# Moving four pieces of a transformer block kernel: the bias split, the norm products, the embedding products and the order of the gate products

## The chip, the cores and the metric

The kernel runs on one core of a Trainium2 chip. The metric is the device time of one launch in microseconds (us); several runs of one kernel are compared by their median, and one further run is profiled. The engines are TensorE (PE, with its weight loads shown apart as PEld), VectorE (DVE), ScalarE (ACT), GpSimd (POOL) and SyncE (SP), which issues all the DMAs of this kernel.

## The reference

One encoder layer on 256 tokens of width 1024, in float32. Cut to what matters here:

```
a = rms_norm(h, g_mix);  proj = a @ w_in                 # 3072 columns: q, k, v and three hyena parts
attn_out = diff_attention(rope(q), rope(k), v, ...)      # 4 heads, two softmax maps each
h_fwd, h_bwd = hyena_filters(...)                        # three layers of sin(freq * (h @ w + b))
z = bidir_long_conv(hv * hx1, h_fwd, h_bwd, hyena_d) * hx0
hyena_out = rms_norm(z by 8 groups, hyena_gn)
h = h + concatenate([attn_out, hyena_out]) @ w_out
h = h + moe_ffn(rms_norm(h, g_ffn), router, 32 experts, top 4, w_gate, w_up, w_down and biases)
e = rms_norm(p @ w_ple, g_ple)                           # the per-layer embedding, 256 -> 1024
gate = sigmoid(h @ w_ple_gate + b_ple_gate)
out = rms_norm(h + gate * e, g_final)
```

Three weight matrices of 4 MB for each of 32 experts make some 400 MB that has to come from HBM.

## The kernel before

The work is written out by hand, one instruction stream for each engine, with semaphores between them: `pe.wait_ge(s["x"], n)` holds everything behind it on that engine until semaphore x has reached n. Nothing reorders the streams, so the order in the code is the order on the engine. The 256 tokens are two tiles of 128 rows (`i` is 0 or 1), and an output of 1024 columns is two halves of 512, so that four banks of PSUM hold the four pieces `n` of a result, tile `n // 2`, half `n % 2`.

The front part has these stages. The input norm and its transposes (PE L708) fill `aT`. `project(n)` makes the twelve pieces of the input projection (PE L643 and L649); between them stand the three filter layers `flt_layer(n)` (PE L621 and L624), whose arguments DVE reduces in `flt_arg(n)` (L1143 to L1148), before ACT takes the sine (L417). `project(2)` and what follows stand behind `flt_layer(1)` on PE. GpSimd splits the two expert bias matrices, of 32 rows and 2048 columns, into three bfloat16 parts that stand below each other in `bias3` (three casts, L386, two subtractions, L390); the inputs lie in ring slot 7, where GpSimd later writes `fsum` and `fdif` (L396, L397). `bias3` is first read by `open_biases()`, behind the routing. `kr` is counted by DVE when the rotated keys are written; DVE's next large work is `decayed(0)` (L1191), which reads PSUM and one tile.

Behind the attention and the long convolution, `out_proj(n, ks)` adds the products of the row blocks `ks` to output piece `n` (PE L818). The blocks 0 to 3 come from the attention (`mixa` counts them), the blocks 4 to 7 from the hyena part (`mixh`). Two norm products, `hyena_norm(n)` (PE L812), wait for the squares `sqh` that ACT makes (L525); ACT's square root (L528) and DVE's reciprocals (L1287) and scalings (L1289) follow, and then `mixh`. `turn_h(i)` transposes tile i of the residual for the router (L782), DVE copies it (L1303), `logits(i)` is its product (L840), and DVE's `choose(i)` picks the experts. `ple(n)` is a piece of the embedding product, two matmuls (L862), which depends on nothing but two early loads. `positions()` (L869 to L873) needs both `choose`s; DVE then makes `sel`, and `gather()` (L934) needs `sel` and the last of four subtractions on GpSimd (`rest`, L411). The experts' blocks follow in a loop: gather, gate and up products (L962, L978), down products (L989, L998), scatter (L944).

SP starts the loads of the expert weights, 2 MB pieces in a ring of nine slots, each behind a wait for the product that frees its slot (`used`) and for an earlier load. Expert 1's first three pieces wait for `mix` 4, the end of the output projection (L309); the others (L309, then L351) wait for `used`, counts of the expert products.

The tail: a last scatter, DVE adds the sums to the residual (L1473), `turn_h2(i)` transposes tile i (PE L1102), ACT and DVE copy it to `hT` (L595, L1476), and four gate products of eight matmuls each (L1121) use it. ACT squares the embedding rows (L599) behind its copies of both tiles, and DVE scales them (L1483) behind its own. For each gate piece DVE and ACT then do bias, sigmoid, product and sum (from L1490), and behind pieces 1 and 3 the final norm of a tile.

Of the kernel before, what the change touches and what calls it, by code (L numbers as in the profile page):

```python
# [22 lines left out]
P = 128  # L23
D = 1024
S = 256
TI = S // P
KD = D // P
# [46 lines left out]
def build(nc, a, out):  # L74
    with ExitStack() as ctx:
# [15 lines left out]
        wple = sb("wple", [P, 2, D])  # L91
        pt = sb("pt", [P, 2, S])
# [77 lines left out]
        hT = place(4096, 2048).rearrange("p (k t) -> p k t", k=KD)  # L170
# [79 lines left out]
        s = {n: sem("s_" + n) for n in names}  # L250
# [122 lines left out]
        def _(pool):  # L373
# [8 lines left out]
            pool.wait_ge(s["aTv"], 4)  # L382
# [232 lines left out]
        def _(pe):  # L615
# [211 lines left out]
            out_proj(0, (0, 1))  # L827
            out_proj(1, (0, 1))
            hyena_norm(0)
            hyena_norm(1)  # L830
            out_proj(2, (0, 1))
            out_proj(3, (0, 1))
# [4 lines left out]
            def logits(i):  # L837
                pe.wait_ge(s["tTs"], 2 * i + 2)
                for k in range(KD):
                    m = pe.matmul(ps[2 * i][:, 0:NE], tokT[i][:, k], rw[:, k], start=k == 0, stop=k == KD - 1)  # L840
                m.then_inc(s["lgt"], 1)

# [12 lines left out]

            turn_h(1)
            logits(1)

            def ple(n):

                for k in range(2):
                    m = pe.matmul(ps[(1, 3, 4, 5)[n]][:], pt[:, k, P * (n // 2):P * (n // 2) + P],  # L862
                                  wple[:, k, 512 * (n % 2):512 * (n % 2) + 512], start=k == 0, stop=k == 1)
                m.then_inc(s["eraw"], 1)
# [137 lines left out]
            pe.wait_ge(d_ple, 32)  # L1002
            for n in range(4):
                ple(n)
# [105 lines left out]
            turn_h2(1)  # L1110
            pe.wait_ge(d_wpg, 32)
            for i in range(TI):
                pe.wait_ge(s["h2Ts"], i + 1)
                pe.wait_ge(s["h2Tv"], i + 1)
            for t in range(3):
                with pe.If(turn_ == t):
                    wpg = tail_places(t)
                    for n in range(4):
                        i, hh = n // 2, n % 2
                        for k in range(KD):  # L1120
                            m = pe.matmul(ps[n][:], hT[:, k, P * i:P * i + P],  # L1121
                                          wpg[k // 4][:, k % 4, 512 * hh:512 * hh + 512],
                                          start=k == 0, stop=k == KD - 1)
                        m.then_inc(s["gate"], 1)
# [473 lines left out]
```

## Time and profile before

| | |
|---|---|
| three runs | 1183.66, 1177.83 and 1183.41 us, median 1183.41 |
| the profiled execution | 1184.54 us, of which the profile's span is 1182.7 |
| PE busy in the span | 959.5 us (81%) |
| DVE, ACT, POOL busy | 260.6, 257.9 and 30.8 us |
| DMA | 420.65 MB, mean 356 GB/s |
| mean granted TensorE clock | 0.933 of full speed |

Times in the profile count from the span's start. A float32 matmul stands in the profile as two records on PE, so eight matmuls are x16 there; the transposes stand as one record each. An idle time in square brackets is that of the engine just before the row, with what ended it.

### The profile page before, as it was taken

What the parts mean: (1) busy time and instruction counts of PE and PEld (TensorE: products, weight loads), DVE (VectorE), ACT (ScalarE), POOL (GpSimd) and SP (SyncE); (2) the same over time, 40 slices, a digit from 0 to 9 for tenths busy, and PEclk for the clock granted to TensorE, in tenths of its full rate; (3) what the DMA queues carried; (4) which work ended last, traced back from release to release, by engine and by line L of the source; (5) the groups of instructions that cost most, each with busy time, mean ns of one, the idle gap of its engine ahead of it and who ended that gap; (6) DMA issues with size and microseconds to landing.
All of it is one profiled execution on the core that took longest, in us unless ns stands there. A gap on an engine that the chain in (4) does not pass through costs nothing.

```text
span 1182.7 us, 19324 instructions
## 1 busy us (share of the span) xinstructions
PE 959.5 (81%) x6682; PEld 426.4 (36%) x6683; DVE 260.6 (22%) x573; ACT 257.9 (22%) x393; POOL 30.8 (3%) x18
## 2 busy tenths in 40 slices
PE   6799999988898688989976766686666668998686
PEld 5557645423333233333322222232222223343232
DVE  3532674301121111211211111111111111111133
ACT  2113323112222111221221111111111111222133
POOL 2201002000000000000000000000000000000000
PEclk9899998999999899999997787899978889999989
DMA  9852344149999999999999999999999999999950
GB/s 328 304 212 78 137 164 175 52 182 423 430 388 431 428 429 428 428 429 372 425 429 431 426 428 431 426 428 431 426 428 431 426 428 432 426 428 432 426 234 36
DMA packets 40603, 420.65 MB, mean 356 GB/s; under 512 B 4935, under 2 KB 6248, under 8 KB 16776
## 3 DMA queue, kind: packets, MB, share of 16 engines
q1 hardware_dynamic: 40584, 420.38, 85.2%
q8 instruction: 14, 0.23, 0.1%
q14 instruction: 5, 0.04, 0.0%
HBM read 419.31 MB, written 1.05 MB: 355 GB/s over the span
## 4 chain that ended last, share of the span: by engine, by line
DMA 45%; PE 45%; DVE 4%; issue 3%; ACT 1%; SPq 0%; DVEq 0%; ACTq 0%
DMA ring<-in_w_up 45%; PE bank L962 9%; PE bank L978 5%; PE bank L998 5%; PE bank L649 5%; PE bank L944 3%; PE bank L989 2%; PE bank L934 2%; PE bank L1121 2%; PE bank L818 2%; PE bank L643 1%; PE bank L862 1%; DVE work L1147 1%; PE bank L698 1%; DVE work L1271 1%
## 5 line engine op out<-in xcount | busy, mean ns | idle before, releaser
L978 PE MATMUL bank<-ring,work 128*32 128x512 f32 x1600 | 226.4, 722 | 111.1 <-DMA ring<-in_w_up 109.7
L962 PE MATMUL bank<-ring,work 128*64 128x512 f32 x704 | 157.8, 600 | 13.5 <-DMA ring<-in_w_up 5.8
L978 PEld LDWEIGHTS bank<-ring,work 128*32 128x32 f32 x1600 | 63.5, 129 | 257.8 <-issue 257.0
L1458 DVE TENSOR_SCALAR work<-bank 64x512 f32<-64x512 f32 x25 | 17.1, 683 | 453.5 <-PE bank L978 453.5
L944 PE MATMUL bank<-work 64*128 64x512 f32 x288 | 73.6, 628 | 26.1 <-issue 26.0
L989 PE MATMUL bank<-ring,work 128*32 128x512 f32 x800 | 91.0, 595 | 3.4 <-issue 2.9
L962 PEld LDWEIGHTS bank<-ring,work 128*64 128x64 f32 x704 | 50.4, 138 | 113.2 <-issue 91.9
L582 ACT ACTIVATE work<-work 64x512 f32<-64x512 f32 x25 | 15.8, 631 | 331.3 <-DVE work L1459 331.3
L998 PE MATMUL bank<-ring,work 128*64 128x512 f32 x352 | 78.0, 595 | 8.0 <-issue 8.0
L649 PE MATMUL bank<-ring 128*128 128x256 f32 x320 | 74.3, 392 | 1.0 <-DVE ring L1157 1.0
L934 PE MATMUL bank<-small,work 128*128 128x64 bf16 x1776 | 71.5, 198 | 0.6 <-DVE small L1351 0.6
L934 PEld LDWEIGHTS bank<-small,work 128*128 128x128 bf16 x1776 | 68.6, 118 | 2.3 <-DVE small L1351 0.6
L649 PEld LDWEIGHTS bank<-ring 128*128 128x128 f32 x320 | 62.0, 196 | 14.1 <-issue 4.2
L1443 DVE TENSOR_SCALAR work<-bank 128x512 f32<-128x512 f32 x11 | 7.6, 692 | 216.5 <-PE bank L962 216.5
L944 PEld LDWEIGHTS bank<-work 64*128 64x128 f32 x288 | 26.5, 189 | 74.6 <-issue 74.6
L590 ACT COPY work<-bank 128x512 f32<-128x512 f32 x36 | 21.1, 586 | 137.1 <-PE bank L998 70.2
L588 ACT ACT_TABLE_LOAD x36 | 46.2, 1283 | 0.6
L998 PEld LDWEIGHTS bank<-ring,work 128*64 128x64 f32 x352 | 25.1, 137 | 52.3 <-issue 52.0
L989 PEld LDWEIGHTS bank<-ring,work 128*32 128x32 f32 x800 | 24.0, 109 | 49.8 <-issue 49.4
L575 ACT ACTIVATE work<-work 128x512 f32<-128x512 f32 x11 | 6.9, 630 | 159.6 <-DVE work L1443 159.6
L582 ACT ACT_TABLE_LOAD x25 | 32.1, 1283 | 19.1 <-issue 19.1
L1453 DVE TENSOR_SCALAR work<-cols,rt,wb 128x128 f32<-128x128 f32 x50 | 15.1, 344 | 66.0 <-PE bank L934 66.0
(268 smaller groups left out, 727.9 us busy)
## 6 DMA issues: line engine op xcount, KB each, us to landing
ring<-in_w_gate SPq DMA_DIRECT2D x62, 2048.0 KB, 28.8
ring<-in_w_up SPq DMA_DIRECT2D x62, 2048.0 KB, 29.2
ring<-in_w_down SPq DMA_DIRECT2D x62, 2048.0 KB, 29.2
ring<-in_w_in SPq DMA_DIRECT2D x6, 2048.0 KB, 15.5
ring<-in_w_out SPq DMA_DIRECT2D x1, 4096.0 KB, 12.6
ring<-in_w_ple_gate SPq DMA_DIRECT2D x2, 2048.0 KB, 30.7
h<-in_x SPq DMA_DIRECT2D x2, 512.0 KB, 4.3
ring<-in_dft SPq DMA_DIRECT2D x4, 256.0 KB, 10.6
```

The lines of the kernel that those rows point to most:

```text
L582: sc.activation(sg[0:SLOTS], g[0:SLOTS], ACT.Sigmoid, scale=ALPHA).then_inc(s["sg"], 1)
L588: sc.copy(xg, ps[6][:]).then_inc(s["gxs"], 1)
L590: sc.copy(y, ps[7][:]).then_inc(s["ye"], CHUNKS)
L649: m = pe.matmul(half(6 + b, c), win[grp][:, k, at:at + P], aT[:, k], start=k == 0, stop=k == KD - 1)
L818: m = pe.matmul(ps[(0, 2, 6, 7)[n]][:], mixT[:, k, P * (n // 2):P * (n // 2) + P], wout[:, k, 512 * (n % 2):512 * (n % 2) + 512], start=k ...
L934: m = pe.matmul(ps[6][:, SLOTS * k:SLOTS * k + SLOTS], tok3[n][:, i, 512 * (k // 4) + k % 4:512 * (k // 4) + 512:4], sel[:, i], start=i + ...
L944: m = pe.matmul(ps[2 * i + hh][:], selT[r, P * i:P * i + P], y[r, :], start=False, stop=False, skip_group_check=True)
L962: m = pe.matmul(ps[bk][64 * hh:64 * hh + 64, :], xg[:, SLOTS * k:SLOTS * k + SLOTS], w[:, j, 512 * hh:512 * hh + 512], start=False, stop=k ...
L978: m = pe.matmul(ps[4][NARROW * q:NARROW * q + NARROW, :], xg[:, SLOTS * k:SLOTS * k + NARROW], (wg, wu)[q // 2][:, j, 512 * (q % 2):512 * ...
L989: m = pe.matmul(ps[7][NARROW * q:NARROW * q + NARROW, :], actT[:, at:at + NARROW], w[:, j, 512 * hh:512 * hh + 512], start=c == 4 and j < ...
L998: m = pe.matmul(ps[7][64 * hh:64 * hh + 64, :], actT[:, at:at + SLOTS], w[:, j, 512 * hh:512 * hh + 512], start=c == 4 and j == 0, stop=c ...
L1121: m = pe.matmul(ps[n][:], hT[:, k, P * i:P * i + P], wpg[k // 4][:, k % 4, 512 * hh:512 * hh + 512], start=k == 0, stop=k == KD - 1)
```

## The change

It does four things.

1. GpSimd's bias split waits for `kr` instead of for the end of the input transposes (`aTv`).
2. On PE the two norm products are issued behind the first products of all four output pieces, instead of behind those of the first two.
3. On PE the four embedding products no longer stand together behind `logits(1)`: the first stands ahead of `turn_h(1)`, the second between `turn_h(1)` and `logits(1)`, and two behind `logits(1)`. `def ple` is moved up, and otherwise as it was. The wait for their loads moves with them.
4. On PE the gate product of piece 0 is issued as soon as tile 0 is transposed and copied, `turn_h2(1)` stands behind it, and the wait for tile 1's copies ahead of piece 2.

```
-            pool.wait_ge(s["aTv"], 4)
+            pool.wait_ge(s["kr"], 1)
             pool.wait_ge(d_bias, 16 * 2 * PARTS)
...
-            out_proj(0, (0, 1))
-            out_proj(1, (0, 1))
+            for n in range(4):
+                out_proj(n, (0, 1))
             hyena_norm(0)
             hyena_norm(1)
-            out_proj(2, (0, 1))
-            out_proj(3, (0, 1))
             pe.wait_ge(s["mixa"], 4)
...
+            pe.wait_ge(d_ple, 32)
+            ple(0)
             turn_h(1)
+            ple(1)
             logits(1)
...
+            ple(2)
+            ple(3)
...
-            pe.wait_ge(d_ple, 32)
-            for n in range(4):
-                ple(n)
             positions()
...
             turn_h2(0)
-            turn_h2(1)
             pe.wait_ge(d_wpg, 32)
-            for i in range(TI):
-                pe.wait_ge(s["h2Ts"], i + 1)
-                pe.wait_ge(s["h2Tv"], i + 1)
+            pe.wait_ge(s["h2Ts"], 1)
+            pe.wait_ge(s["h2Tv"], 1)
...
                     wpg = tail_places(t)
-                    for n in range(4):
-                        i, hh = n // 2, n % 2
-                        for k in range(KD):
-                            m = pe.matmul(ps[n][:], hT[:, k, P * i:P * i + P],
-                                          wpg[k // 4][:, k % 4, 512 * hh:512 * hh + 512],
-                                          start=k == 0, stop=k == KD - 1)
-                        m.then_inc(s["gate"], 1)
+                    final_gate(0, wpg)
+                    turn_h2(1)
+                    final_gate(1, wpg)
+                    pe.wait_ge(s["h2Ts"], 2)
+                    pe.wait_ge(s["h2Tv"], 2)
+                    final_gate(2, wpg)
+                    final_gate(3, wpg)
```

What PE issues from the first output products to the position products, where L818 is the output projection, L812 the norm products, L782 the transposes for the router, L840 (L838 after) the router's products and L862 (L844 after) the embedding products. First as it was:

```order
L818 MATMUL bank<-ring 128x512 x4
L812 MATMUL bank<-ring,cols 128x512 x2
L818 MATMUL bank<-ring 128x512 x24
L782 MATMUL bank<-cols,h 128x128 x8
L818 MATMUL bank<-ring 128x512 x2
L840 MATMUL bank<-rw,work 128x32 x8
L818 MATMUL bank<-ring 128x512 x2
L782 MATMUL bank<-cols,h 128x128 x8
L840 MATMUL bank<-rw,work 128x32 x8
L862 MATMUL bank<-wple,pt 128x512 x8
L869 MATMUL bank<-rt,cols 128x32
```

Then, the same place of PE's stream in the changed kernel:

```order
L818 MATMUL bank<-ring 128x512 x8
L812 MATMUL bank<-ring,cols 128x512 x2
L818 MATMUL bank<-ring 128x512 x20
L782 MATMUL bank<-cols,h 128x128 x8
L818 MATMUL bank<-ring 128x512 x2
L838 MATMUL bank<-rw,work 128x32 x8
L818 MATMUL bank<-ring 128x512 x2
L844 MATMUL bank<-wple,pt 128x512 x2
L782 MATMUL bank<-cols,h 128x128 x8
L844 MATMUL bank<-wple,pt 128x512 x2
L838 MATMUL bank<-rw,work 128x32 x8
L844 MATMUL bank<-wple,pt 128x512 x4
```

Four output matmuls went ahead of the two norm products, and four of the eight embedding matmuls went ahead of the second router product, two on each side of the transposes.

In the tail of PE's stream (L1102 the transposes of the residual, L1121 before and L1118 after the gate products, each branch standing three times, for three places of the weights) the difference begins so:

```order
-L1102 MATMUL bank<-cols,h 128x128 x16
-L1116 COMPARE_AND_BRANCH
-L1121 MATMUL bank<-ring,work 128x512 x32
-L1116 UNCONDITIONAL_BRANCH
```

and on its other side:

```order
+L1102 MATMUL bank<-cols,h 128x128 x8
+L1123 COMPARE_AND_BRANCH
+L1118 MATMUL bank<-ring,work 128x512 x8
+L1102 MATMUL bank<-cols,h 128x128 x8
+L1118 MATMUL bank<-ring,work 128x512 x24
+L1123 UNCONDITIONAL_BRANCH
```

Eight of the sixteen transposes moved behind the first eight gate matmuls, into the branch.

## Rows read from the trace of the kernel before

**Rows 1.** The page, the span in 40 slices: granted clock and DMA, in tenths

```profile
PEclk9899998999999899999997787899978889999989
DMA  9852344149999999999999999999999999999950
```

**Rows 2.** Timeline of SP, the load behind the first expert products; then the critical chain

```profile
253.83 0.33 SPq L309 DMA_DIRECT2D ring<-in_w_up  x1
...
362.91 19.27 DMA ring<-in_w_up
```

**Rows 3.** Timeline of POOL: start us, length us, engine, line, operation, idle before

```profile
22.18 1.89 POOL L386 CAST bias<-ring 96x2048 bf16<-96x2048 f32 x1 [21.76 <-DMA ring<-in_b_up]
...
88.83 2.35 POOL L396 TENSOR_TENSOR ring<-work 128x1024 f32<-128x1024 f32 x1 [52.45 <-DVE work L1191]
```

**Rows 4.** Timeline of DVE, first and second filter argument, then `decayed(0)`

```profile
21.74 0.54 DVE L1143 TENSOR_SCALAR work<-bank,cols 64x256 f32<-64x256 f32 x1 [8.67 <-PE bank L621]
...
28.40 8.26 DVE L1147 SCALAR_TENSOR_TENSOR work<-work 64x256 f32<-64x256 f32 x3
...
38.64 0.54 DVE L1143 TENSOR_SCALAR work<-bank,cols 64x256 f32<-64x256 f32 x1 [1.52 <-PE bank L624]
...
41.20 0.28 DVE L1148 TENSOR_SCALAR work<-work 64x256 f32<-64x256 f32 x1
...
75.26 1.45 DVE L1191 TENSOR_TENSOR work<-bank,ring 128x512 f32<-128x512 f32 x2 [4.46 <-PE bank L666]
```

**Rows 5.** Timeline of PE around the second filter layer; then `flt_out(1)`

```profile
21.63 7.17 PE L649 MATMUL bank<-ring 128*128 128x256 f32 x32
37.48 1.11 PE L624 MATMUL bank<-work 64*64 64x256 f32 x2 [8.68 <-ACT work L417]
38.53 9.95 PE L649 MATMUL bank<-ring 128*128 128x256 f32 x32
...
83.98 1.88 PE L666 MATMUL bank<-ring,work 64*128 64x512 f32 x4
```

**Rows 6.** Timeline of PE and DVE around the norm products

```profile
156.59 3.60 PE L818 MATMUL bank<-ring 128*128 128x512 f32 x8
162.12 1.12 PE L812 MATMUL bank<-ring,cols 128*128 128x512 f32 x2 [1.94 <-ACT ring L525]
...
164.45 3.35 DVE L1287 RECIPROCAL work<-work 128x512 f32<-128x512 f32 x1 [1.13 <-ACT work L528]
...
165.69 21.45 PE L818 MATMUL bank<-ring 128*128 128x512 f32 x48
```

**Rows 7.** Timeline of PE, POOL and DVE from the transposes of tile 1 to the first gather

```profile
194.70 1.09 PE L782 MATMUL bank<-cols,h 128*128 128x128 f32 x8 [1.46 <-DVE h L1309]
196.74 2.69 PE L840 MATMUL bank<-rw,work 128*128 128x32 f32 x16 [0.95 <-DVE work L1303]
199.24 9.78 PE L862 MATMUL bank<-wple,pt 128*128 128x512 f32 x16
...
202.50 2.12 POOL L411 TENSOR_TENSOR work<-work 128x1024 bf16<-128x1024 f32 x1 [1.16 <-ACT work L537]
...
210.39 1.79 PE L934 MATMUL bank<-small,work 128*128 128x64 bf16 x48 [0.57 <-DVE small L1351]
```

**Rows 8.** Timeline of PE and DVE in the tail

```profile
1143.35 0.69 DVE L1476 COPY work<-bank 128x512 f32<-128x512 f32 x1 [0.61 <-PE bank L1102]
...
1145.63 27.73 PE L1121 MATMUL bank<-ring,work 128*128 128x512 f32 x64 [1.40 <-DVE work L1476]
...
1148.49 2.48 DVE L1483 SCALAR_TENSOR_TENSOR work<-work,small 128x1024 f32<-128x1024 f32 x2
...
1159.66 0.69 DVE L1490 TENSOR_TENSOR work<-bank,work 128x512 f32<-128x512 f32 x1 [4.06 <-PE bank L1121]
...
1173.39 0.69 DVE L1490 TENSOR_TENSOR work<-bank,work 128x512 f32<-128x512 f32 x1 [4.06 <-PE bank L1121]
```

**Rows 9.** Granted clock by windows of 2 us: window, length, busy of PE, PEld, DVE, ACT, POOL, PEclk, DMA share, GB/s

```profile
40.00:42.00 2.00, 2.00 (x6) 1.64 (x5) 1.38 (x4) 0.42 (x1) 0.00 (x0) 0.50 1.08 391
```

More of the change, by code:

```diff
@@ L841, in logits, with ple @@
                 m.then_inc(s["lgt"], 1)
+            def ple(n):
+                for k in range(2):
+                    m = pe.matmul(ps[(1, 3, 4, 5)[n]][:], pt[:, k, P * (n // 2):P * (n // 2) + P],
+                                  wple[:, k, 512 * (n % 2):512 * (n % 2) + 512], start=k == 0, stop=k == 1)
+                m.then_inc(s["eraw"], 1)
             pe.wait_ge(s["mixh"], 2)
@@ L853, in _ @@
             out_proj(3, (6, 7), True)
+            pe.wait_ge(d_ple, 32)
+            ple(0)
             turn_h(1)
+            ple(1)
             logits(1)
[L859 to L864, printed above, removed]
+            ple(2)
+            ple(3)
             def positions():
@@ L1109, in _, with final_gate @@
             turn_h2(0)
-            turn_h2(1)
             pe.wait_ge(d_wpg, 32)
-            for i in range(TI):
-                pe.wait_ge(s["h2Ts"], i + 1)
-                pe.wait_ge(s["h2Tv"], i + 1)
+            pe.wait_ge(s["h2Ts"], 1)
+            pe.wait_ge(s["h2Tv"], 1)
+            def final_gate(n, wpg):
+                i, hh = n // 2, n % 2
+                for k in range(KD):
+                    m = pe.matmul(ps[n][:], hT[:, k, P * i:P * i + P], wpg[k // 4][:, k % 4, 512 * hh:512 * hh + 512],
+                                  start=k == 0, stop=k == KD - 1)
+                m.then_inc(s["gate"], 1)
             for t in range(3):
```

## The prediction

> **What bounds the kernel now.** I read the page's slices first [rows 1]. The DMA line stands at 9 from the tenth slice (266 us) to the 38th: for three quarters of the span the kernel is fed by a stream of weights at its full rate. In the first nine slices it is not: there the digits fall to 1. So the question for anything in the front is whether it moves the moment at which the stream starts. SP's timeline answers it [rows 2]: the first load that stands behind an expert product is issued at 253.83, when PE has reached that product, and the critical chain runs over PE all the way there and only at 362.91 first changes to DMA for long. Every wait behind that point (a slot freed, a load landed, a block's gather) is relative to the first expert product or to an earlier load. I therefore take a microsecond saved on PE before the first gather as a microsecond at the end. The stream's own length, and PE's work inside it, do not change.
>
> The front itself I read on PE's timeline, looking for its idle brackets and for what released them [rows 5 to 7], and then on the engine that released it. Three places stand out: 8.68 us of idle ahead of the second filter layer, 1.94 ahead of the norm products, and a series of small holes around tile 1's transposes and router product. Each is followed by a stretch in which PE's clock is granted at 0.50, which is 1.2 GHz instead of 2.4 [rows 9]: a hole costs itself, and then some matmuls at twice their price.
>
> **Edit 1, the bias split.** DVE's first filter argument starts at 21.74; GpSimd's split starts at 22.18 and, by the idle of 52.45 ahead of its next operation at 88.83, ends at 36.38 [rows 3]. In that time three of DVE's operations take 8.26 us together (2.75 each, and they are small). The second filter argument is the same work without GpSimd beside it and takes 38.64 to 41.48, 2.84 us [rows 4]. Without the split beside it the first would end at 21.74 + 2.84 = 24.6, ACT's sine half a microsecond later, and PE, which ends `project(1)` at 21.63 + 7.17 = 28.80, would find it done. So the hole of 8.68 goes whole. Behind it the filter product took 1.11 and `project(2)` 9.95, where `project(1)` took 7.17 [rows 5]; PE would not have stopped, so I give them the full clock: 2.78 and half of 1.11. Sum: 8.68 + 2.78 + 0.55 = **12.0 us**. Lower bound 8.7, if the clock falls anyway. The weights of `project(2)` aren't late for it: the bias loads were issued behind them on the same queue and had landed at 22.18 [rows 3].
>
> Where the split goes: DVE goes idle at 75.26 - 4.46 = 70.8, two tiny operations behind `kr`; so `kr` comes at 70.5 in the old times and at 58.5 in the new. It takes 14.2 us (22.18 to 36.38), so it ends at 72.7. Queued behind it on GpSimd is `fsum`, released at 88.83 before, 76.8 now: 4 us of slack. On DVE the two small operations on lambda and `decayed(0)` (1.45 us, old start 75.26, new 63.3 [rows 4]) fall beside it. No row shows an operation that reads PSUM and one tile beside a split. Bounds: nothing, or each of the four is held to the end of a GpSimd operation, as in the first argument. The fourth of the split's five operations ends at about 58.5 + 12.3 = 70.8 (the fifth takes 1.9), and the filter product that needs the result stands at 84.0 - 12 = 72 on PE [rows 4, 5]. Either way it is covered, so I cost it at 0; if the cover were gone, it would be up to 7 us. The Trainium skill (page "SBUF — State Buffer", section "Who interferes with whom") says that a VectorE instruction with two inputs in SBUF is held by a GpSimd one that reads SBUF, for its whole length, and one with a single SBUF input outside the fast modes isn't. By that rule `decayed(0)` would not be held at all, and the slack before PE would be some 7 us instead of 1.2; the sum has 0 for it by the rule and by the bound from the rows. The trace agrees with its first half: 2.75 us each beside GpSimd, where the whole second argument, eight operations, takes 2.84 alone [rows 4]. Its second half no row here shows.
>
> **Edit 2, the norm products.** The price of a matmul record at full clock is 27.73 / 64 = 0.433 us [rows 8], so a 128x512 matmul is 0.867. Before, from the end of the first four matmuls (156.59 + 3.60 = 160.19) to the end of the output run (165.69 + 21.45 = 187.14) lie 26.95 us, in which PE does 2 + 24 matmuls, worth 26 x 0.867 = 22.5 [rows 6]. The moved four matmuls end at 163.65; the squares are ready by then (the first norm product was released at 162.1; the second ended at 165.69 and took some 1.7 at half clock, so it was released by 164), so at most some tenths are waited: **4.4 us**. What could be late next is `mixh`: the chain over ACT and DVE starts with the first norm product's end, at 163.6 before (ACT's 0.7 us ahead of the reciprocal at 164.45) and 164.5 now, so it is 0.9 late. Two reciprocals of 3.35 and two pairs of scalings of some 0.9 make 8.5, so `mixh` 4 comes at 164.45 + 0.9 + 8.5 = 173.9. PE needs it after the norm products, eight matmuls and two more: 163.65 + 1.73 + 6.93 + 1.73 = 174.0. Just hidden. Bounds: 2.5 (only the idle) and 4.9.
>
> **Edit 3, the embedding products.** PE ended the output run at 194.70 - 1.46 = 193.24. Now `ple(0)` fills 193.24 to 194.97, and tile 1's transposes, which DVE released at 194.70, start 0.27 late; they end at 196.0. `ple(1)` goes to 197.7, `logits(1)`, released at 196.7 before, starts 1.0 late, but at full clock: its 2.69 ended at 199.43; I take 1.9 (between half and whole of 2.69, as records of 32 columns are not all clock), so it ends at 199.6. Then two products, 3.47, to 203.1, where four took until 209.02 (9.78, or 0.61 a record [rows 7]). `positions` needs DVE's `choose(1)`, hidden then as now. The gather stood 210.39 - 209.02 = 1.37 behind; that would be 204.4, but it also needs GpSimd's last subtraction, 202.50 + 2.12 = 204.62, plus the 0.2 by which tile 1 is late. So the gather starts at 204.8 and the gain is **5.6 us**; GpSimd is the next thing late, 0.4 behind. Bounds: 1.7, with the clock at 0.50 as before (the router product 0.8 longer, the two products 3.5), and 6.
>
> **Edit 4, the tail.** Tile 0's second half is copied from 1143.35 for 0.69 us. The transposes of tile 1 ended at 1145.63 - 1.40 = 1144.23, and of the 1.40 of idle 0.69 is such a copy and 0.7 the handover and the branch. With tile 0 alone the gate products begin at 1144.04 + 0.7 = 1144.7, 0.9 earlier. The eight transposes that now stand inside the gate run cost about 1.0 at full clock (x8 took 1.09 in rows 7). That is **0**. Behind them: ACT's and DVE's copies of tile 1 come after the first gate product, and the scaled embedding is late. Before, it was done at 1148.49 + 2.48 = 1150.97, 6.74 after the transposes' end. Now the transposes end at 1144.7 + 6.9 + 1.0 = 1152.6, the scaling at 1159.3, and DVE's chain of the first gate piece starts 6.5 us late. Pieces: the first took 2.8 (from the first gate product's end, 1145.63 + 6.93 + 0.2, to 1159.66 - 4.06), the second and third 9.67 (1159.66 to 1173.39 - 4.06). 1159.3 + 2.8 + 9.67 = 1171.8, ahead of the last gate product at 1173.4 [rows 8]. The 4.06 us of idle that covered this shrinks to 1.6, and the end does not move. Bounds: +3.5 us if half of the first gate product runs at 1.2 GHz, as after the hole of rows 5 (four of its matmuls at twice 0.867); -0.9 if the transposes cost nothing there.
>
> **Sum.** 12.0 + 4.4 + 5.6 + 0 = 22.0 us. The profiled execution was 1184.54 (1182.7 of span), 1.1 above the median of the runs, so 1162.5 there and **1161.4** for the median. Lower and upper gain by the bounds: 8.7 + 2.5 + 1.7 - 3.5 = 9.4, and 12 + 4.9 + 6 + 0.9 = 23.8.
>
> **Rivals.**
>
> *The slow clock stays* (chance 0.10). The holes go, but PE is still granted 0.50 for stretches, as in rows 9. What speaks against it is that each such stretch in the front follows a hole, and there are none left but 1.2 us ahead of the gather. Gain 9.4 to 15, time 1168 to 1174. The Trainium skill ("TensorE: Matmul & The Clock Gate", section "What's actually happening") holds that the slow state is the default that activity releases, and that the moment of the change varies from run to run. That makes the half-clock terms the unsure ones.
>
> *The stream swallows it* (0.04). If expert 1's first loads, issued at the end of the output projection, set when its block can start, the gain is only that of edits 1 and 2, 16.4: 1167. Against it: these loads are issued at 193.3, 60 us ahead of the one in rows 2, and were not what PE waited for.
>
> *Edit 1 doesn't remove the hole* (0.04), because something else than DVE was late there, or because the split beside `decayed(0)` costs what it saved: gain 10, time 1173. Against: both engines' rows name each other.
>
> *Slower* (0.03). The granted clock of PE in the long expert part could fall. PE sets the pace there from 253.83 to 362.91 at least, 109 us by the chain [rows 2]. The gain of 22 is used up when the mean clock in these falls from 1.00 to 109 / 131 = 0.83, and beyond that it is slower: 1190 at 109 / 138 = 0.79. For it speaks only that PE has fewer rests; against it that it was granted the full clock in every long busy stretch before [rows 1].
>
> **From cases to numbers.** The forecast has 0.77, and 0.02 goes to no gain for a reason that I don't see. The forecast's own range is 1158 to 1166. The range of 8 in 10 must take in the clock rival and the scatter of the runs (1177.83 to 1183.66, one of three 5.6 lower): 1156 to 1171. A difference under 0.5% (5.9 us) is about what can't be told from none. Only the last rival and that remainder lie above 1177.5: faster 0.95, within 0.02, slower 0.03.
>
> **What would show it.** Edit 1: PE's idle ahead of L624 gone and the second `project` run at 7.2; GpSimd's first cast at about 58.5; L1191 still near 0.7 each or longer, and PE without a new hole ahead of L666. Edit 2: no idle ahead of L812. Edit 3: the gather about 22 us earlier than 210.39, released by GpSimd. Edit 4: gate products for 28.7 us with transposes in them, DVE's last L1490 released by PE. And SP's load of 253.83 at 232. I am wrong if that load moves by 22 and the end doesn't, or if new idle stands ahead of a `mixh` or a `fsum` wait.

## The result, and the profile after

| | before | after |
|---|---|---|
| median of the runs | 1183.54 us (1177.83 to 1186.03, 4 runs) | 1166.11 us (1163.80 to 1167.62, 4 runs) |
| ratio | 1 | 0.9858, 95% interval 0.9817 to 0.9898 |
| the profiled execution | 1184.54 us, span 1182.7 | 1163.80 us, span 1161.9 |
| PE busy in the span | 959.5 us | 951.5 us |
| mean granted clock | 0.933 | 0.940 |
| DMA, mean | 356 GB/s | 362 GB/s |

The kernel became faster, by 17.4 us between the medians, where 22.0 were forecast. The two profiled executions differ by more, 20.7 us; it matters below that the median and the one profiled pair don't agree.

The slices of the page, as in [rows 1]: the front is a little shorter, the stream as long as before.

```profile
PEclk9999999899999899999998788898888879999998
DMA  9952235199999999999999999999999999999950
```

SP's timeline and the critical chain, as in [rows 2]. The load behind the first expert products (SPq is SyncE's queue) was issued at 253.83 and comes at 233.06, 20.77 earlier; the first long piece of DMA on the chain began at 362.91 and begins at 342.11, 20.80 earlier. What the front wins arrives at the stream whole, and stays.

```profile
233.06 0.33 SPq L309 DMA_DIRECT2D ring<-in_w_up  x1
...
342.11 19.25 DMA ring<-in_w_up
```

**Edit 1.** PE's timeline around the second filter layer (start us, length us, engine, line, records). It is the place of [rows 5], and no row of it has an idle bracket any more: the filter product takes 0.64, and `project(2)` 7.17. The first product of the rotation of the queries (L656) begins at 36.18; it was at 48.32.

```profile
21.50 7.17 PE L649 MATMUL bank<-ring 128*128 128x256 f32 x32
28.60 0.64 PE L624 MATMUL bank<-work 64*64 64x256 f32 x2
29.17 7.17 PE L649 MATMUL bank<-ring 128*128 128x256 f32 x32
36.18 1.88 PE L656 MATMUL bank<-work,cols 128*128 128x512 f32 x4
```

DVE's timeline: the first filter argument, alone now, then `decayed(0)`. The three operations of 8.26 us in [rows 4] take 1.32.

```profile
22.82 1.32 DVE L1154 SCALAR_TENSOR_TENSOR work<-work 64x256 f32<-64x256 f32 x3
...
63.12 1.45 DVE L1198 TENSOR_TENSOR work<-bank,ring 128x512 f32<-128x512 f32 x2 [4.46 <-PE bank L666]
```

GpSimd's timeline, the split in its new place and `fsum` behind it, for [rows 3].

```profile
58.46 1.89 POOL L386 CAST bias<-ring 96x2048 bf16<-96x2048 f32 x1 [58.04 <-DVE work L1180]
60.43 4.07 POOL L390 TENSOR_TENSOR ring<-ring,bias 64x2048 f32<-64x2048 f32 x1
...
70.64 1.88 POOL L386 CAST bias<-ring 32x2048 bf16<-32x2048 f32 x1
76.69 2.35 POOL L396 TENSOR_TENSOR ring<-work 128x1024 f32<-128x1024 f32 x1 [4.16 <-DVE work L1198]
```

The split lies from 58.46 to 72.5, and `decayed(0)` (63.12 to 64.57) stands beside the subtraction of 60.43 to 64.50. It takes 1.45 for two, to the hundredth what it took without GpSimd in [rows 4]: an operation that reads PSUM and one tile is not held.

**Edits 2 and 3.** PE's timeline from the first output products to the first expert products, for [rows 6, 7].

```profile
144.44 7.03 PE L818 MATMUL bank<-ring 128*128 128x512 f32 x16
151.31 1.88 PE L812 MATMUL bank<-ring,cols 128*128 128x512 f32 x4
153.03 17.48 PE L818 MATMUL bank<-ring 128*128 128x512 f32 x40
170.35 1.04 PE L782 MATMUL bank<-cols,h 128*128 128x128 f32 x8
...
178.16 1.04 PE L782 MATMUL bank<-cols,h 128*128 128x128 f32 x8
179.04 1.88 PE L844 MATMUL bank<-wple,pt 128*128 128x512 f32 x4
180.75 1.87 PE L838 MATMUL bank<-rw,work 128*128 128x32 f32 x16
...
188.31 1.78 PE L937 MATMUL bank<-small,work 128*128 128x64 bf16 x48 [1.36 <-DVE small L1358]
...
193.80 5.18 PE L965 MATMUL bank<-ring,work 128*64 128x512 f32 x16
...
199.29 3.65 PE L965 MATMUL bank<-ring,work 128*64 128x512 f32 x16
```

No idle stands ahead of the norm products (L812) and none around tile 1's transposes. (L937 is the gather, L934 before; L965 the gate and up products, L962 before.) The gather (L937) starts at 188.31, 22.08 earlier. But of the first expert products the first sixteen records take 5.18 and the next sixteen 3.65. In the kernel before, the first took 3.65 as well:

```profile
215.77 3.65 PE L962 MATMUL bank<-ring,work 128*64 128x512 f32 x16
```

The windows of 2 us (window, length, busy of PE, PEld, DVE, ACT, POOL, granted clock, DMA share, GB/s) show the granted clock fall there, from 1.00 to 0.50 (2.4 to 1.2 GHz), behind many short operations:

```profile
192.00:194.00 2.00, 1.90 (x22) 1.63 (x24) 1.17 (x9) 0.00 (x0) 0.00 (x0) 0.87 0.49 205
194.00:196.00 2.00, 2.00 (x6) 0.57 (x6) 0.44 (x2) 0.00 (x0) 0.00 (x0) 0.50 0.00 0
196.00:198.00 2.00, 2.00 (x10) 0.56 (x8) 0.00 (x0) 1.28 (x1) 0.00 (x0) 0.77 0.00 0
```

**Edit 4.** PE and DVE in the tail, for [rows 8] (L1483 is here DVE's copy, L1476 before, and L1497 the first operation of a gate piece, L1490 before). The gate products with the transposes of tile 1 in them run from 1124.01 to 1152.61, and DVE's last wait for them is 1.74 us where it was 4.06.

```profile
1124.01 7.12 PE L1118 MATMUL bank<-ring,work 128*128 128x512 f32 x16 [1.40 <-DVE work L1483]
1130.97 1.04 PE L1102 MATMUL bank<-cols,h 128*128 128x128 f32 x8
1131.84 20.77 PE L1118 MATMUL bank<-ring,work 128*128 128x512 f32 x48
```

```profile
1152.65 0.69 DVE L1497 TENSOR_TENSOR work<-bank,work 128x512 f32<-128x512 f32 x1 [1.74 <-PE bank L1118]
```

### The profile page after: what moved, and what is told of

It reads as the page before. It is cut to its first block, busy times and chain, and to the rows that moved or that the text cites. A ratio compares the mean times of both kernels' runs of the same rounds, so it can differ in the third digit from the quotient of the medians.

```text
span 1161.9 us, 19324 instructions
## 1 busy us (share of the span) xinstructions
PE 951.5 (82%) x6682; PEld 423.9 (36%) x6683; DVE 248.9 (21%) x573; ACT 257.6 (22%) x393; POOL 30.7 (3%) x18
## 3 DMA queue, kind: packets, MB, share of 16 engines
HBM read 419.31 MB, written 1.05 MB: 362 GB/s over the span
## 4 chain that ended last, share of the span: by engine, by line
DMA 47%; PE 46%; issue 3%; DVE 2%; ACT 1%; SPq 0%; DVEq 0%; ACTq 0%
DMA ring<-in_w_up 46%; PE bank L965 9%; PE bank L981 6%; PE bank L1001 5%; PE bank L649 5%; PE bank L947 3%; PE bank L992 2%; PE bank L1118 2%; PE bank L818 2%; PE bank L937 2%; PE bank L643 1%; DMA ring<-in_w_down 1%; PE bank L698 1%; PE bank L790 1%; PE bank L844 1%
## 5 line engine op out<-in xcount | busy, mean ns | idle before, releaser
L965 PE MATMUL bank<-ring,work 128*64 128x512 f32 x704 | 159.1, 604 | 12.0 <-DMA ring<-in_w_up 5.6
L965 PEld LDWEIGHTS bank<-ring,work 128*64 128x64 f32 x704 | 50.5, 139 | 113.0 <-issue 92.4
L937 PE MATMUL bank<-small,work 128*128 128x64 bf16 x1776 | 72.4, 199 | 1.4 <-DVE small L1358 1.4
L649 PE MATMUL bank<-ring 128*128 128x256 f32 x320 | 71.5, 382 | 1.0 <-DVE ring L1164 1.0
L937 PEld LDWEIGHTS bank<-small,work 128*128 128x128 bf16 x1776 | 69.5, 118 | 3.2 <-DVE small L1358 1.4
L649 PEld LDWEIGHTS bank<-ring 128*128 128x128 f32 x320 | 60.1, 190 | 12.8 <-issue 3.8
## 6 DMA issues: line engine op xcount, KB each, us to landing
ring<-in_dft SPq DMA_DIRECT2D x4, 256.0 KB, 10.4
```

The lines of the kernel that those rows point to most:

```text
L649: m = pe.matmul(half(6 + b, c), win[grp][:, k, at:at + P], aT[:, k], start=k == 0, stop=k == KD - 1)
L937: m = pe.matmul(ps[6][:, SLOTS * k:SLOTS * k + SLOTS], tok3[n][:, i, 512 * (k // 4) + k % 4:512 * (k // 4) + 512:4], sel[:, i], start=i + ...
L965: m = pe.matmul(ps[bk][64 * hh:64 * hh + 64, :], xg[:, SLOTS * k:SLOTS * k + SLOTS], w[:, j, 512 * hh:512 * hh + 512], start=False, stop=k ...
```

## The experiments

The theory is that of the prediction: edit 1 takes the split away from beside DVE's filter argument, which GpSimd held; edits 2 and 3 fill PE's holes, and with them the clock stays. The rivals are that edit 1 works through something else than the lock between the two engines, that the clock gives part of it back, and, for the missing 4 us, that edit 4 costs something.

Each kernel was timed beside the kernel before on the same chip. `project(0)` began between 13.85 and 14.87 us in the traces, whatever the kernel, so lengths of segments are compared, not times of day. The table has four of them, in us: A from the first `project` record (L649) to the first product of the rotation (L656), which edit 1 shortens (the column beside it is its first piece, `project(0)`); B from the first output product (L818) to tile 0's transposes (L782), edit 2's; C from there to the gather, edit 3's; and D, the length of the first sixteen records of the first gate and up products.

| kernel | edits in it | A | `project(0)` | B | C | D |
|---|---|---|---|---|---|---|
| before | none | 34.34 | 7.14 | 30.39 | 23.41 | 3.65 |
| only2 | 2 | 34.11 | 7.14 | 25.91 | 21.74 | 3.65 |
| only3 | 3 | 31.57 | 7.14 | 29.87 | 17.97 | 5.35 |
| only4 | 4 | 33.81 | 9.50 | 29.90 | 23.39 | 3.65 |
| only1 | 1 | 22.34 | 7.15 | 28.80 | 23.39 | 3.65 |
| after | all | 22.33 | 7.14 | 25.91 | 17.96 | 5.18 |
| again5 | all | 22.33 | 7.14 | 25.91 | 17.96 | 5.35 |
| without4 | 1 to 3 | 24.61 | 9.42 | 25.91 | 17.96 | 5.32 |
| fill | all, and a product moved | 22.33 | 7.14 | 25.90 | 17.96 | 5.30 |
| best | all, and three moves | 22.34 | 7.14 | 25.91 | 17.88 | 5.35 |
| rotq | all, split at 40.7 | 24.72 | 9.53 | 25.91 | 17.96 | 3.65 |
| fd2 | all, split at 67.3 | 24.82 | 9.62 | 25.91 | 17.96 | 5.35 |
| fd4 | all, split at 76.7 | 22.33 | 7.14 | 25.91 | 17.96 | 5.35 |

### again5: the changed kernel once more

No edit.

> The changed kernel once more, in five rounds. The profiled executions lie 20.7 us apart (1184.5 and 1163.8) and the medians 17.4. If the four runs of each were too few, the ratio comes nearer to the profile's 0.9825, that is 1162 to 1164 for 1183.5. If a part of the gain is really lost in most executions, it stays at 0.985 or above. In this run's own trace the first load behind an expert product should stand at 232 to 234, 20 to 21 us ahead of before's 253.83.

Median 1166.35 us (1162.70 to 1167.18, 5 runs) beside 1184.40 (9 runs): 0.9843, interval 0.9827 to 0.9860. The gain of the change is 17 to 18 us between medians in both measurements, and not 22.

### only1: edit 1 alone

```
-            pool.wait_ge(s["aTv"], 4)
+            pool.wait_ge(s["kr"], 1)
```

> Edit 1 alone. The theory that GpSimd's split holds DVE's small operations says: first filter argument 2.8 us, no idle ahead of the second filter layer, and every later PE row of the front 12.0 us earlier, to the first expert product; the total 12 us less, ratio 0.990. The rival that the weight stream swallows front gains says under 3 us of it at the end. The rival that the split costs as much beside its new neighbours says 5 us or less, with a new idle on PE between 58 and 80 us.

Median 1173.58 us (1172.06 to 1174.14, 4 runs): 0.9912, interval 0.9897 to 0.9927, which is 10.4 us of 1184.40, between 8.6 and 12.2. In its trace the hole is gone, as in the changed kernel, and A is 12.0 shorter than in the trace of before; so the time alone can't tell 10.4 from the forecast of 12.0.

### only2: edit 2 alone

```
-            out_proj(0, (0, 1))
-            out_proj(1, (0, 1))
+            for n in range(4):
+                out_proj(n, (0, 1))
             hyena_norm(0)
             hyena_norm(1)
-            out_proj(2, (0, 1))
-            out_proj(3, (0, 1))
```

> Edit 2 alone. The theory (idle of 1.94 us filled, and no matmul at half clock behind it) says that the transposes of tile 0 (186.98 before) stand at 182.5, and the total falls by 4.5 us, ratio 0.996. If only the idle went and the clock fell anyway, it is 2.5 us. If mixh becomes the wait, there is new idle ahead of an output product and under 2.5 us.

Median 1179.08 us (1178.18 to 1179.97, 5 runs): 0.9956, interval 0.9942 to 0.9969, or 5.2 us. B falls from 30.39 to 25.91, and behind it C is 21.74 where it was 23.41, since the clock was at 0.50 there for a shorter time (the second router product takes 1.98 us for 2.69, the embedding products 8.81 for 9.78). One trace doesn't tell whether edit 2 did that or the execution.

### only3: edit 3 alone

```
+            pe.wait_ge(d_ple, 32)
+            ple(0)
             turn_h(1)
+            ple(1)
             logits(1)
...
+            ple(2)
+            ple(3)
```

> Edit 3 alone. The theory says that the gather (210.39 before) stands at 204.9, held by GpSimd's last subtraction and by DVE's selection beside it, and that the clock falls in the thin stretch behind it, so that the first expert products run 1.3 us longer: 4.2 us less at the first load behind an expert product and at the end, ratio 0.9965. If the fall of the clock there was chance, it is 5.5 us.

Median 1179.72 us (1178.35 to 1180.16, 5 runs): 0.9960, interval 0.9947 to 0.9974, or 4.7 us. C falls to 17.97, 5.44 less than before, and D rises from 3.65 to 5.35. Nothing else of the change stands in this kernel, and over the table D is long in eight of nine traces with edit 3 and in none of four without it. So it is edit 3 that brings the fall of the clock behind the gather, in most executions and not in all (rotq has 3.65).

### without4: edits 1 to 3, the tail as it was

```
             turn_h2(0)
+            turn_h2(1)
...
-                    final_gate(0, wpg)
-                    turn_h2(1)
-                    final_gate(1, wpg)
```

> Edits 1 to 3 without the new tail. The prediction's sum for edit 4 is 0 (0.9 earlier start, 0.9 to 1.0 for the eight transposes in the run), so this should lie within 1 us of the changed kernel's 1166. The rival that the tail gives something by a clock that rises earlier says 1 to 2 us slower than the changed kernel; the rival that its transposes and the late embedding rows cost says 1 us or more faster.

Median 1166.90 us (1164.98 to 1167.49, 4 runs) beside 1184.26 (11 runs): 0.9852, interval 0.9838 to 0.9866. That is the changed kernel's ratio within the intervals: the missing 4 us are not edit 4's. From the last scatter's start to the end of the gate products it takes 34.92 us, and the changed kernel 34.65.

Its trace shows the first thing that I hadn't reckoned with. PE's timeline has `project(0)` so, and the windows of 2 us below it, of without4 and then of the changed kernel, give the records in the same time:

```profile
14.03 9.42 PE L649 MATMUL bank<-ring 128*128 128x256 f32 x32 [0.97 <-DVE ring L1157]
```

```profile
14.00:16.00 2.00, 1.97 (x5) 1.64 (x6) 0.00 (x0) 1.23 (x1) 0.00 (x0) 1.00 1.05 388
16.00:18.00 2.00, 2.00 (x6) 1.56 (x5) 0.00 (x0) 0.00 (x0) 0.00 (x0) 1.00 1.10 361
```

```profile
14.00:16.00 2.00, 2.00 (x10) 1.77 (x11) 0.00 (x0) 1.05 (x1) 0.00 (x0) 1.00 1.06 390
16.00:18.00 2.00, 2.00 (x11) 1.77 (x10) 0.00 (x0) 0.00 (x0) 0.00 (x0) 1.00 1.09 372
```

In four microseconds without4 has 11 matmul records and the changed kernel 21, though the column of the granted clock (the third from the end) has 1.00 in both. The whole piece takes 9.42 instead of 7.14. PE's code is the same up to there. Four of the thirteen traces have this (only4, without4, rotq, fd2), with and without edit 1, so it is a matter of the execution, not of the kernel.

### only4: edit 4 alone

```
             turn_h2(0)
-            turn_h2(1)
...
+                    final_gate(0, wpg)
+                    turn_h2(1)
+                    final_gate(1, wpg)
```

> Edit 4 alone. Predicted 0. The traces so far say that the stretch from the last scatter to the end of the gate products takes 34.65 us with the new tail, whatever stands in front, and 34.9 with the old one where the clock rises at the same place (35.7 in the profile of before, where it rose later): 0.2 to 0.3 us less, which timing can't tell from none, ratio 0.999 to 1.000. The rival that the late embedding rows reach the end says new idle of PE or of DVE's last chain and 1 us more.

Median 1183.36 us (1174.88 to 1186.39, 12 runs) beside 1184.10 (19 runs): 0.9984, interval 0.9967 to 1.0002. Edit 4 is worth nothing that this can tell. The trace of only4 gives the second half of the account of `project(0)`: PE around the second filter layer, in a kernel that has the hole and an execution in which the first piece was slow.

```profile
14.14 9.50 PE L649 MATMUL bank<-ring 128*128 128x256 f32 x32 [0.98 <-ACT ring L430]
...
38.10 1.11 PE L624 MATMUL bank<-work 64*64 64x256 f32 x2 [6.78 <-ACT work L417]
```

`project(0)` is 2.4 us longer than in [rows 5], and the hole 1.9 us shorter, 6.78 for 8.68. The hole's end is set by the split, and the split by the moment the bias loads land: its first cast began at 22.42, its last ended at 36.55, and the last of DVE's three operations, beside it, at 37.28. In the profile of before these were 36.38 and 36.66, though DVE had begun 2.5 earlier there. So in this trace the slow `project(0)` was paid out of the hole; with the hole gone it is paid in full (A is 24.6 to 24.8 then). It is the one trace with the hole and a slow `project(0)`.

### rotq: the split waits for the rotated queries instead

```
-            pool.wait_ge(s["kr"], 1)
+            pool.wait_ge(s["rotq"], 1)
```

The split then stands at 40.7 us, beside the rotation of the queries and the third filter argument.

> The changed kernel with GpSimd's split released by the rotation of the queries (about 38 us) instead of by the rotated keys (58.5). Theory: what counts is what DVE has beside the split. Here that is the two additions of the rotation, with two inputs in SBUF, and the third filter argument, so DVE's seven operations there are held to the ends of GpSimd's, the third sine is some 9 us late, and PE has a hole of 6 to 10 us ahead of project(4), with slow clock behind it: 8 to 12 us slower than the changed kernel. Rival: the split only hurt while the weights for it were landing and PE was cold; then no change.

Median 1177.31 us (1175.55 to 1179.71, 6 runs): 0.9948, interval 0.9936 to 0.9960, some 11 us above the changed kernel. DVE's timeline has in one stretch the operations that are held and those that aren't, each beside the same GpSimd work, whose timeline follows, and then PE's:

```profile
40.67 1.29 DVE L1176 TENSOR_TENSOR work<-bank,work 128x512 f32<-128x512 f32 x2 [5.97 <-PE bank L656]
41.99 1.67 DVE L1179 TENSOR_TENSOR work<-work 128x1024 f32<-128x1024 f32 x1
43.70 4.97 DVE L1180 TENSOR_TENSOR work<-work 128x1024 f32<-128x1024 f32 x1
48.60 0.53 DVE L1150 TENSOR_SCALAR work<-bank,cols 64x256 f32<-64x256 f32 x1
49.16 1.41 DVE L1151 TENSOR_SCALAR work<-work 64x256 f32<-64x256 f32 x1
50.60 4.09 DVE L1152 TENSOR_SCALAR work<-work 64x256 f32<-64x256 f32 x1
```

```profile
42.67 4.92 POOL L390 TENSOR_TENSOR ring<-ring,bias 64x2048 f32<-64x2048 f32 x1
47.66 2.77 POOL L386 CAST bias<-ring 64x2048 bf16<-64x2048 f32 x1
50.50 4.04 POOL L390 TENSOR_TENSOR ring<-ring,bias 32x2048 f32<-32x2048 f32 x1
```

```profile
59.06 9.18 PE L643 MATMUL bank<-ring 128*128 128x512 f32 x16 [10.75 <-ACT work L439]
```

L1180 takes 1.23 alone and 4.97 here, and ends at 48.67, 1.08 behind the end of GpSimd's subtraction at 47.59; L1152 takes 0.28 alone and 4.09 here, until 54.69, and the second subtraction ends at 54.54. The two that read PSUM, L1176 at 1.29 for two and L1150 at 0.53, take what they take alone. GpSimd pays too: its subtraction is 4.92 for 4.07, and its cast 2.77 for 1.88. The Trainium skill ("SBUF — State Buffer", section "Who interferes with whom") has it so: the pair of ports is an exclusive lock, taken by VectorE instructions with two inputs in SBUF and by `tensor_scalar` in its fast form, for the whole instruction, whichever comes first. The trace agrees in each of the rows above. The rival, that edit 1 works through something else, falls: the same stall of DVE comes back with the same cause at another place, and PE's hole of 10.75 with it (its releaser, L439, is a copy that stands behind the third sine on ACT). The hole is a little longer than the 6 to 10 expected.

### fd2 and fd4: the split later still

```
-            pool.wait_ge(s["kr"], 1)
+            pool.wait_ge(s["fd"], 2)
```

and 4 in place of 2: the split starts at 67.29 and at 76.71.

> The changed kernel with GpSimd's split released by the second product of decayed(0), some 6 us later than by kr: about 64.6 to 78.8. Beside it are now DVE operations that read PSUM and one tile, and two reductions of PSUM. By the rule that only operations with two inputs in SBUF (or in the fast modes) are held, none of them is longer than before, fsum is 2 us late (78.9 instead of 76.7) and PE, which reads it at 81.8, doesn't notice: the time is that of the changed kernel, 1165 to 1167. If such operations are held too, DVE loses up to 10 us there and PE gets a hole.

> The changed kernel with the split released by the last product of decayed(1), 76.7 us: it ends at 91, fsum follows at 93.3 where PE reads it at 81.8, so PE has a hole of some 11 us ahead of the first spectrum and slow clock behind it, 11 to 14 us slower than the changed kernel. It measures the room that the split's new place has: the sum said 4 us on GpSimd and 2.8 more on PE. The rival that PE has other room there says under 8 us.

fd2: median 1167.22 us (1164.96 to 1169.47, 5 runs), 0.9860, interval 0.9838 to 0.9882, no different from the changed kernel; beside its split DVE's operations that read PSUM and one tile are as long as ever (L1207 0.48, L1219 1.28 for two). fd4: median 1178.99 us (1178.07 to 1180.41, 8 runs), 0.9961, interval 0.9948 to 0.9975, some 12 us above it. GpSimd and PE in fd2, and then GpSimd, DVE and PE in fd4:

```profile
81.42 2.34 POOL L396 TENSOR_TENSOR ring<-work 128x1024 f32<-128x1024 f32 x1
...
84.47 3.70 PE L698 MATMUL bank<-ring 128*128 128x512 f32 x8
```

```profile
90.83 2.34 POOL L396 TENSOR_TENSOR ring<-work 128x1024 f32<-128x1024 f32 x1
...
84.75 6.16 DVE L1233 TENSOR_SCALAR work<-work,small 128x256 f32<-128x256 f32 x2
90.94 4.99 DVE L1236 SCALAR_TENSOR_TENSOR work<-work,small 128x256 f32<-128x256 f32 x2
...
93.31 6.48 PE L698 MATMUL bank<-ring 128*128 128x512 f32 x8 [11.32 <-POOL ring L396]
```

In fd2 `fsum` follows the split without the idle of 4.16 that it had, ends at 83.76, and PE wants it at 84.47: 0.7 us is left of the slack. In fd4 `fsum` ends at 93.17, PE has waited 11.32 for it, and the eight records behind take 6.48 instead of 3.70. That is 14.1 us together. The cost here is the queue behind the split on GpSimd. The lock is seen again (L1233 took 0.62 for two in fd2, 6.16 here), but it isn't what PE waited for. fd2's front stood 2.65 us late, by its `project(0)` almost alone (A in the table), so its split is 6.2 later than the changed kernel's in the same terms, and fd4's 18.1. The new place had room for some 7 us more, and not for 18.

### fill: an embedding product into the last hole

The changed kernel has 1.36 us of idle ahead of the gather. If it was this that let the clock fall behind it, an embedding product there should keep it up, and D be 3.65 again.

```
             ple(2)
-            ple(3)
...
             positions()
+            ple(3)
```

> The changed kernel with the fourth embedding product behind the position products instead of ahead of them. Theory: the gather stays where it is (held by GpSimd's last subtraction and DVE's selection), but the idle of 1.37 us ahead of it is filled, the clock doesn't fall behind it, and the first sixteen records of expert products take 3.65 us instead of 5.2 to 5.4: the first load behind an expert product and the end 1.6 us earlier. Rival: the clock falls there for the thin work behind the gather, which is unchanged; then 0. If the position products are late themselves, the gather is late by up to 0.5 us.

Median 1164.91 us (1164.31 to 1168.26, 5 runs) beside 1184.26: 0.9845, interval 0.9832 to 0.9859, not to be told from the changed kernel. PE is busy from 186.40 up to the gather, with 0.98 of idle left just ahead of that, and the clock falls all the same. PE's timeline, and a window:

```profile
187.40 1.98 PE L844 MATMUL bank<-wple,pt 128*128 128x512 f32 x4
...
194.69 5.30 PE L964 MATMUL bank<-ring,work 128*64 128x512 f32 x16
```

```profile
196.00:198.00 2.00, 2.00 (x6) 0.47 (x4) 0.00 (x0) 0.80 (x1) 0.00 (x0) 0.50 0.00 0
```

My theory that it takes the idle of 1.36 directly ahead of the gather falls. The 0.98 that is left is still more than the 0.57 of the kernels without edit 3, so fill doesn't acquit idle as such; but rotq, with 1.37 there, kept the clock.

### best: with the two other small waits taken out

fill, and the last `rest` subtraction on DVE behind `choose(1)` instead of on GpSimd, and the gate product's wait for DVE's copy only ahead of its fifth matmul.

```
-                for n in range(2):
+                for n in range(2 - i):
...
             choose(1)
+            dve.wait_ge(s["hi"], 4)
+            dve.tensor_tensor(tok3[2][:, 1], tok[:, 1], tok3[1][:, 1], ALU.subtract).then_inc(s["rest"], 1)
...
-            pe.wait_ge(s["h2Tv"], 1)
...
+                    if n == 0 and k == 4:
+                        pe.wait_ge(s["h2Tv"], 1)
```

> The kernel of fill, and two more small edits: the last of the four subtractions for the gather is done by DVE behind its second choice instead of by GpSimd, and the first gate product waits for DVE's half of the copies only ahead of its fifth matmul. Theory: nothing holds DVE's selection any more, so the gather is 0.4 to 0.7 us earlier than in fill, and the gate products begin 0.5 to 0.8 us earlier behind the transposes: 2.5 to 3 us less than the changed kernel in all, 1163 to 1164. Rival: DVE's subtraction is late for its own selection, and the gather comes no earlier than in fill.

Median 1166.01 us (1163.73 to 1166.42, 5 runs): 0.9850, interval 0.9838 to 0.9863. In the trace the selection on DVE (two operations) takes 0.42 where fill has 1.68, held by GpSimd, and from the last scatter to the end of the gate products it takes 34.03 instead of 34.65. But PE, filled with the fourth embedding product, starts the gather 17.88 behind tile 0's transposes, where fill has 17.96. Together these are about 1 us, below what the runs can tell. No kernel here beats the changed one.

## Why the prediction was right in sign and too large in size

The median of 1166.11 lies 4.7 us above the forecast, within the range of 1156 to 1171, and just past the end of the forecast's own range of 1158 to 1166.

**What bounds the kernel** held: the load forecast for 232 was issued at 233.06, and the stream kept the 20.8 us.

**Edit 1** was forecast at 12.0, and in the profiled pair it is that: L656 comes 12.1 earlier, by 0.1 because the input was. As a term of the median's sum it was mis-sized. Segment A, over the traces, is 34.34, 34.11, 31.57 and 33.81 us without edit 1 (mean 33.5), and with it 22.3 in six traces and 24.6 to 24.8 in three (mean 23.1). The mean difference is 10.3, and only1 measured 10.4. Two things that I took as fixed vary between executions: the length of the hole (6.8 to 8.8), which hangs on which of DVE's operations just slip in ahead of the split, so that tenths decide over one wait of 2 us (in only3 DVE began 1.05 ahead of the first cast, and its last wait ended with GpSimd's fourth operation; before it began 0.44 ahead and waited for all five), and `project(0)` at 7.1 or at 9.4 to 9.6, which the hole absorbed in the one trace that shows it. The forecast took the one profiled execution of before, in which the hole was nearly the longest seen. I had bounded this term by 8.7 from below and then took its upper end. That term is the step of the sum that was mis-sized: 12.0 for 10.3. Where the split went, all was as forecast: the first cast at 58.46 (58.5), `decayed(0)` not held, GpSimd with 4.16 us of slack (4).

**Edit 2**: 4.4 forecast, 4.48 in the profiled pair. Over the traces B is 30.39, 28.80, 29.87 and 29.90 without it (mean 29.7) and 25.91 always with it: 3.8. `mixh` wasn't late: the output run has no idle in it.

**Edit 3**: the gather was forecast 5.6 earlier, and came 5.45 earlier in the profiled pair. That GpSimd's last subtraction would be the next thing late was half right. It ends at 188.04 (185.91 + 2.13), and DVE's selection for the gather, which the row names as releaser, is held by it until then and ends at 188.25:

```profile
187.03 1.22 DVE L1358 TENSOR_SCALAR small<-cols,rt 128x64 bf16<-128x64 f32 x2
```

The step of edit 3 that failed is the sum's silence on the clock behind the gather, with the sentence under the first rival that no hole was left but "1.2 us ahead of the gather", and that so the clock would stay. It fell behind the gather in eight of nine traces with edit 3, and in none of four without it: D is 5.1 in the mean instead of 3.65, a loss of 1.5. C is 23.0 in the mean without edit 3 (21.74 in only2, 23.4 in the other three), so the net is 23.0 - 18.0 - 1.5 = 3.5.

**Edit 4**: 0 forecast, and it is near that: 34.65 in the traces, for 34.88 to 35.07 in only1, only2, only3 and without4 and 35.74 before, in the mean 0.4 shorter, with 1.74 of idle left for the 1.6 forecast.

The sum over the means is 10.3 + 3.8 + 3.5 + 0.4 = 18.0, and the two measurements of the changed kernel gave 17.4 and 18.1 between medians. That they fit so well is in part luck, as each mean without an edit rests on four or five traces. By their ratios the single edits measured 10.4, 5.2, 4.7 and 1.9, in sum 22.2, and the whole change 16.8 and 18.6; each single one has an interval of about 1.5 to 2 us to either side. So the times alone don't settle how the four terms share the difference, nor whether the edits overlap; the traces show two places where they can: only2 shortens C as well, and a slow `project(0)` costs only where edit 1 has closed the hole.

Of the rivals, *the slow clock stays* had a true part: the clock did fall, with only 1.36 us of idle ahead of the gather, but it cost 1.5 us and not 7. *The stream swallows it* and *edit 1 doesn't remove the hole* are out, by SP's load and by PE's rows. Nor is there a sign of *slower*: over the whole span the clock was 0.940 for 0.933. Only the product behind the last long wait for DMA took 6.29 us where before's profiled execution had 4.93; the other eleven traces have 5.3 to 6.5 there, whatever edits are in them, so before's was the lucky one and the row is no cost of the change:

```profile
1099.47 6.29 PE L981 MATMUL bank<-ring,work 128*32 128x512 f32 x32 [6.15 <-DMA ring<-in_w_up]
```

**What stays open.** Why the clock falls behind the gather. The idle directly ahead of it isn't needed (fill) and isn't enough (rotq). The stretch of short operations between the gather and the expert products is there in the kernels without edit 3 too, in which it didn't fall; in all four of these it had been at 0.50 some 7 to 13 us earlier, around the second router product (198 to 204 us in the profile of before), and was back at 1.00 by the gather. rotq has the same code in that place as the changed kernel and didn't have it either. Its front stood 15.4 us later, but that alone doesn't explain it: fd4's gather stood 14.3 later and only3's 14.0, and there the clock fell. So I can't say more than that edit 3 makes it likely. Open as well is what makes `project(0)` slow in some executions. I did not try to put long matmuls between the short ones.

## What to carry to other kernels

A small VectorE operation of the kinds held here (two inputs in SBUF, or a `tensor_scalar` from SBUF to SBUF) costs, beside a GpSimd one, what is left of the GpSimd one: 4.09 us for 0.28 in rotq. Those that read PSUM cost nothing extra. So put GpSimd's long pieces where VectorE reads PSUM or rests, and check the queue behind them on GpSimd as well as the lock. A hole on TensorE can also hide variations ahead of it, as in only4: take the gain of closing it from several executions, as the mean of the segment's length with and without, and count it at its mean and not at the one profiled. And a clock that "stays up since the holes are gone" is a term to give a range of its own.

## What the runs showed of the hardware

- Both engines pay for the lock: GpSimd's subtraction 4.92 us instead of 4.07 and its cast 2.77 instead of 1.88 in rotq. Even tiny VectorE operations take part: a 128x4 `tensor_scalar` took 1.60 us beside the split in fd2 and 0.17 in the changed kernel.
- PE's first long piece took either 7.1 or 9.4 to 9.6 us (nine and four traces), whatever the kernel, with the column of the granted clock at 1.00 in its first windows either way (read in without4 and in the changed kernel). That it is the clock nonetheless is a reading of the records, which take about twice as long there. The Trainium skill ("TensorE: Matmul & The Clock Gate", section "What's actually happening") says of the change of state that its moment varies from run to run; these lengths agree with it, if they are the clock's.
- The clock fell to 0.50 for some 3 us behind a stretch, from the gather on, in which PE had no idle of more than 0.4 us and only short operations (in the changed kernel with 1.36 us of idle just ahead of the gather); the same stretch left it at 1.00 in the four traces without edit 3 and in rotq.
